# The first expert tile's row list built from the prefix sums, gate values and tile tables on GpSimd, the gates' list product between two expert products

## The edit

The change builds a second, small list product for the first tile alone. Its operands come straight from the prefix sums (`ps[:, 0, 0:NB]`, the positions inside expert 0) and from the mask `msum` of expert 0, so they need no list positions; its result gives `idx_g` and starts the first gather. VectorE forms these operands ahead of the list positions. The full lists follow, with the gates worked out before their operands. The four `lval` operations and the tile tables move from VectorE to GpSimd, where they stand in the queue between the first and the second gather (the table's reduction becomes four additions). The gates' list product moves on TensorE from ahead of the first transposes to between the gate product and the up product of the first tile. VectorE splits the first tile's transposed rows right after `ltok`, and the weight quarters after it. Nine `keep_busy` matmuls are added and six taken away.

```diff
@@ -173,8 +173,11 @@
     tchg = route("tchg", [P, 33])
     lemp = route("lemp", [P, 32])
     lrow = at("lrow", A3, [P, 2, NB, P], F32R)
+
+    lrow0 = at("lrow0", A0 + 8192, [P, NB, P], F32R)
+    lfrm0 = at("lfrm0", A0 + 2560, [P, NB, 32], F32R)
     lfrm = at("lfrm", A0 + 2048, [P, 2, NB, 32], F32R)
-    lval = at("lval", A0 + 2560, [P, 2, NB, 2, 32], F32R)
+    lval = at("lval", A0 + 9216, [P, 2, NB, 2, 32], F32R)
     leq = at("leq", A0 + 3584, [P, 2, NB, 32])
 
     NC = 4
@@ -339,6 +342,12 @@
         list_operands = sem("list_operands")
         list_mm = sem("list_mm")
         lists_ready = sem("lists_ready")
+        tincl_ready = sem("tincl_ready")
+        first_operands = sem("first_operands")
+        first_mm = sem("first_mm")
+        gates_split = sem("gates_split")
+        gate_values = sem("gate_values")
+        tiles_ready = sem("tiles_ready")
         we_landed = [[sem(f"we_landed{j}_{i}") for i in range(NC)] for j in range(3)]
         hi_ready = [sem(f"hi_ready{j}") for j in range(3)]
         lo_ready = [sem(f"lo_ready{j}") for j in range(3)]
@@ -619,6 +628,40 @@
 
             pool.wait_ge(first_index, 1)
             gather()
+
+            G = nc.gpsimd
+
+            def tile_tables():
+
+                pool.wait_ge(tincl_ready, 1)
+                step(G.tensor_tensor(tcmp[:], iota_row[:, 0:33].unsqueeze(2).to_broadcast([P, 33, NE]),
+                                     tincl[:].unsqueeze(1).to_broadcast([P, 33, NE]), ALU.subtract))
+                step(G.tensor_scalar(tcmp[:], tcmp[:], 0.0, None, ALU.is_ge))
+                for w in (8, 4, 2):
+                    step(G.tensor_tensor(tcmp[:, :, 0:w], tcmp[:, :, 0:w], tcmp[:, :, w:2 * w], ALU.add))
+                step(G.tensor_tensor(texp[:], tcmp[:, :, 0], tcmp[:, :, 1], ALU.add))
+                step(G.tensor_copy(texp_i[:], texp[:]))
+                step(G.tensor_tensor(tchg[:, 0:32], texp[:, 1:33], texp[:, 0:32], ALU.subtract))
+                step(G.tensor_scalar(tchg[:, 0:32], tchg[:, 0:32], 0.0, None, ALU.is_gt))
+                step(G.tensor_copy(tfirst_i[:, 1:32], tchg[:, 0:31]))
+                step(G.tensor_scalar(texp[:, 0:32], texp[:, 0:32], float(NE - 1), None, ALU.is_lt))
+                step(G.tensor_tensor(tchg[:, 0:32], tchg[:, 0:32], texp[:, 0:32], ALU.mult))
+                step(G.tensor_copy(tlast_i[:], tchg[:, 0:32]))
+                step(G.tensor_copy(tiles_i[:, 0:1], tincl[:, NE - 1:NE]))
+                G.tensor_scalar(tiles_i[:, 1:2], tincl[:, NE - 1:NE], -1.0, None, ALU.add).then_inc(tiles_ready, 1)
+
+            def gate_rows():
+
+                pool.wait_ge(gates_split, 1)
+                each = [P, NB, 32]
+                for j in range(2):
+                    pool.wait_ge(list_operands, j + 1)
+                    for half, part in enumerate((gates_hi, gates_lo)):
+                        G.tensor_tensor(lval[:, j, :, half, :], leq[:, j, :, :],
+                                        part[:, j, :].bitcast(F32).unsqueeze(2).to_broadcast(each), ALU.mult).then_inc(gate_values, 1)
+
+            gate_rows()
+            tile_tables()
             pool.wait_ge(lists_ready, 1)
             def next_rows(g):
 
@@ -644,7 +687,7 @@
             pool.wait_ge(gather_index, 1)
             gather()
             next_rows(2)
-            pool.wait_ge(lists_ready, 2)
+            pool.wait_ge(tiles_ready, 1)
             nt1 = pool.value_load(tiles_i[0:1, 1:2], min_val=NE - 1, max_val=MAX_TILES - 1)
             with pool.Fori(1, nt1) as g:
                 next_rows(g + 2)
@@ -917,7 +960,7 @@
             x_evac_halves(1)
             silu(0)
             x_evac_halves(2)
-            act.wait_ge(lists_ready, 2)
+            act.wait_ge(tiles_ready, 1)
             nt = act.value_load(tiles_i[0:1, 0:1], min_val=NE, max_val=MAX_TILES)
             with act.Fori(1, nt) as g:
                 e = act.value_load(texp_i[0:1, bass.ds(g, 1)], min_val=0, max_val=NE - 1)
@@ -1181,6 +1224,13 @@
                                 whi[NC * j + c][:].rearrange("p k n -> p (k n)").bitcast(F32),
                                 ALU.subtract).then_inc(lo_ready[j], 1)
 
+            def x_low_halves(count):
+                for s, (ready, done) in enumerate(((half_hi, half_lo), (mxt_evac, mxT_lo))):
+                    dve.wait_ge(ready, count)
+                    V.tensor_tensor(xTl[:, 4 * s:4 * s + 4, :].rearrange("p k n -> p (k n)"), ps[:, 2 + s, :],
+                                    xTh[:, 4 * s:4 * s + 4, :].rearrange("p k n -> p (k n)").bitcast(F32),
+                                    ALU.subtract).then_inc(done, 1)
+
             def logits_out(bb):
                 if bb == 0:
                     dve.wait_ge(br_landed, 128)
@@ -1253,11 +1303,17 @@
             V.tensor_tensor(edif[:], etop2[:], etop1[:], ALU.subtract).then_inc(route_max, 1)
 
             low(0, 0, 1)
+            step(V.tensor_tensor(lfrm0[:], msum[:, 0, :].unsqueeze(2).to_broadcast([P, NB, 32]),
+                                 tok1[:].unsqueeze(2).to_broadcast([P, NB, 32]), ALU.mult))
+            dve.wait_ge(prefix_done, 1)
+            V.tensor_tensor(lrow0[:], iota_row[:].unsqueeze(1).to_broadcast([P, NB, P]),
+                            ps[:, 0, 0:NB].unsqueeze(2).to_broadcast([P, NB, P]), ALU.is_equal).then_inc(first_operands, 1)
             dve.wait_ge(prefix_done, 2)
             step(V.tensor_tensor(tfull[:], ps[:, 1, 0:NE].unsqueeze(2).to_broadcast([P, NE, NB]),
                                  full[:].unsqueeze(1).to_broadcast([P, NE, NB]), ALU.is_gt))
             step(V.tensor_reduce(out=ntile[:], in_=tfull[:], axis=AX.X, op=ALU.add))
-            step(V.tensor_tensor_scan(tincl[:], ones[:, 0:NE], ntile[:], 0.0, ALU.mult, ALU.add))
+            V.tensor_tensor_scan(tincl[:], ones[:, 0:NE], ntile[:], 0.0, ALU.mult, ALU.add).then_inc(tincl_ready, 1)
+            dve.wait_ge(tincl_ready, 1)
             step(V.tensor_tensor(texcl[:], tincl[:], ntile[:], ALU.subtract))
 
             step(V.scalar_tensor_tensor(out=slotm[:], in0=texcl[:].unsqueeze(2).to_broadcast([P, NE, NB]), scalar=float(P),
@@ -1268,6 +1324,19 @@
             step(V.tensor_scalar(srow_i[:], slot_i[:], P - 1, None, ALU.bitwise_and))
             step(V.tensor_scalar(scol_i[:], slot_i[:], 7, None, ALU.logical_shift_right))
 
+            dve.wait_ge(first_mm, 1)
+            step(V.scalar_tensor_tensor(out=lemp[:, 0:1], in0=ps[:, 6, 0:1], scalar=0.0, in1=pad1[:, 0:1], op0=ALU.is_equal, op1=ALU.mult))
+            V.scalar_tensor_tensor(out=idx_g[:, 0:1], in0=ps[:, 6, 0:1], scalar=-1.0, in1=lemp[:, 0:1], op0=ALU.add,
+                                   op1=ALU.add).then_inc(first_index, 1)
+            dve.wait_ge(route_exp, 1)
+            step(V.tensor_reduce(out=gsum[:], in_=gexp[:], axis=AX.X, op=ALU.add))
+            step(V.tensor_scalar(esum[:], edif[:], 1.0, None, ALU.add))
+            step(V.tensor_tensor(gsum[:], gsum[:], esum[:], ALU.mult))
+            step(V.reciprocal(gates[:, 0, :], gsum[:]))
+            step(V.tensor_tensor(gates[:, 1, :], gates[:, 0, :], edif[:], ALU.mult))
+            step(V.tensor_copy(gates_hi[:], gates[:]))
+            V.tensor_tensor(gates_lo[:], gates[:], gates_hi[:].bitcast(F32), ALU.subtract).then_inc(gates_split, 1)
+
             each = [P, NB, 32]
             for j in range(2):
                 step(V.tensor_tensor(leq[:, j, :, :], iota_row[:, 0:32].unsqueeze(1).to_broadcast(each),
@@ -1276,44 +1345,21 @@
                 V.tensor_tensor(lrow[:, j, :, :], iota_row[:].unsqueeze(1).to_broadcast([P, NB, P]),
                                 srow_i[:, j, :].unsqueeze(2).to_broadcast([P, NB, P]), ALU.is_equal).then_inc(list_operands, 1)
 
-            dve.wait_ge(route_exp, 1)
-            step(V.tensor_reduce(out=gsum[:], in_=gexp[:], axis=AX.X, op=ALU.add))
-            step(V.tensor_scalar(esum[:], edif[:], 1.0, None, ALU.add))
-            step(V.tensor_tensor(gsum[:], gsum[:], esum[:], ALU.mult))
-            step(V.reciprocal(gates[:, 0, :], gsum[:]))
-            step(V.tensor_tensor(gates[:, 1, :], gates[:, 0, :], edif[:], ALU.mult))
-
             low(0, 1, 2)
+            dve.wait_ge(first_index, 1)
             dve.wait_ge(list_mm, 1)
             step(V.scalar_tensor_tensor(out=lemp[:], in0=ps[:, 4, 0:32], scalar=0.0, in1=pad1[:], op0=ALU.is_equal, op1=ALU.mult))
-            V.scalar_tensor_tensor(out=idx_g[:, 0:1], in0=ps[:, 4, 0:1], scalar=-1.0, in1=lemp[:, 0:1], op0=ALU.add,
-                                   op1=ALU.add).then_inc(first_index, 1)
             V.scalar_tensor_tensor(out=ltok[:], in0=ps[:, 4, 0:32], scalar=-1.0, in1=lemp[:], op0=ALU.add,
                                    op1=ALU.add).then_inc(lists_ready, 1)
-            step(V.tensor_copy(gates_hi[:], gates[:]))
-            step(V.tensor_tensor(gates_lo[:], gates[:], gates_hi[:].bitcast(F32), ALU.subtract))
-            for j in range(2):
-                for half, part in enumerate((gates_hi, gates_lo)):
```

(58 more changed lines are left out.)

## The program it belongs to

```python
def hier_moe(xt, w_rg, b_rg, w_re, b_re, w_g, w_u, w_d):
    xf = xt.astype(f32)
    p_group = jax.nn.softmax(xf @ w_rg + b_rg, axis=-1)
    g_gate, g_idx = lax.top_k(p_group, 1)
    e_logits = jnp.einsum('td,gde->tge', xf, w_re) + b_re
    sel = jnp.take_along_axis(e_logits, g_idx[:, :, None], axis=1)[:, 0]
    e_w, e_idx = lax.top_k(jax.nn.softmax(sel, axis=-1), 2)
    e_w = e_w / jnp.sum(e_w, axis=-1, keepdims=True)
    gates = g_gate * e_w
    expert_id = g_idx * EXPERTS_PER_GROUP + e_idx
    dense_gates = jnp.einsum('tk,tke->te', gates, jax.nn.one_hot(expert_id, N_EXPERTS, dtype=f32))
    y = jnp.zeros_like(xf)
    for e in range(N_EXPERTS):            # 16 experts, inner width 512
        hid = jax.nn.silu(xt @ w_g[e]) * (xt @ w_u[e])
        y = y + dense_gates[:, e:e + 1] * (hid @ w_d[e])
    return y
# around it: h = x + mixer(rmsnorm(x));  out = h + hier_moe(rmsnorm(h))
```

## Where the time went without the edit

| what | value |
|---|---|
| time, median of 3 runs | 985.29 us (982.76 to 987.43) |
| the profiled execution's own time | 981.41 us |
| its span in the profile | 979.4 us |
| TensorE busy / VectorE / ScalarE / GpSimd | 95% / 64% / 54% / 12% |
| last router value to first expert product (504.94 to 530.83 us) | 25.9 us |
| granted TensorE clock, 518.0 to 520.5 us | 0.98 |
| granted TensorE clock, 520.5 to 527.0 us | 0.50 |
| granted TensorE clock, 527.0 to 531.0 us | 0.55 |
| granted TensorE clock, 531.0 to 545.0 us | 1.00 |
| TensorE busy, 560 to 680 us | 120.0 of 120 us |

### Profiler output for the unedited kernel

The page is one execution under the profiler, slowest core; times in us unless marked ns, Lnnn a source line. Parts: engine busy times, 40 slices in busy tenths (PEclk is TensorE's granted clock), DMA queues, the critical chain, the costliest instruction groups (busy, mean ns, idle before and its releaser), DMA issues.

```text
span 979.4 us, 13576 instructions
## 1 busy us (share of the span) xinstructions
PE 926.3 (95%) x4511; PEld 760.6 (78%) x4512; DVE 631.0 (64%) x862; ACT 527.1 (54%) x768; POOL 116.1 (12%) x164
## 2 busy tenths in 40 slices
PE   4999999999999987999999999999999999999993
PEld 3877767776878876888888788888888888888882
DVE  6655557889749998333249665756576667767541
ACT  7366655333148887322243466656565656666531
POOL 1000000111200110200000121111211111211111
PEclk8999999999999998999997999999999999999998
DMA  8211111447849700443255697979899797979923
GB/s 253 65 44 44 44 43 57 127 129 187 224 128 243 159 2 1 172 151 110 106 203 202 201 364 223 343 247 322 278 287 352 236 360 219 359 237 339 284 44 43
DMA packets 92437, 181.87 MB, mean 186 GB/s; under 512 B 13765, under 2 KB 34290, under 8 KB 92402
## 3 DMA queue, kind: packets, MB, share of 16 engines
q1 hardware_dynamic: 82498, 146.80, 45.3%
q0 software_dynamic: 9904, 34.61, 14.2%
HBM read 150.98 MB, written 30.41 MB: 185 GB/s over the span
## 4 chain that ended last, share of the span: by engine, by line
PE 75%; DVE 12%; ACT 7%; issue 3%; DMA 2%; POOL 0%; SPq 0%; DVEq 0%; ACTq 0%; POOLq 0%
PE ps L1663 40%; PE ps L1396 10%; PE ps L1493 9%; PE ps L1477 5%; DVE rt L1064 4%; PE ps L1634 2%; ACT pr L834 2%; PE ps L1571 1%; DVE pr L1129 1%; PE ps L1527 1%; PE ps L1444 1%; PE ps L1670 1%; PE ps L1510 1%; DVE st_lo L1068 1%; PE ps L1541 1%
## 5 line engine op out<-in xcount | busy, mean ns | idle before, releaser
L1180 DVE TENSOR_TENSOR wlo<-raw,whi 128x1024 fp32r<-128x1024 f32 x192 | 225.3, 1221 | 49.8 <-ACT whi L880 47.3
L880 ACT ACTIVATE whi<-raw 128x1024 fp32r<-128x1024 f32 x192 | 196.0, 1056 | 34.4 <-PE ps L1663 24.1
L1663 PE MATMUL ps<-whi,xTh 128*128 128x512 f32 x384 | 153.6, 400 | 1.7 <-DVE xTl L1340 1.7
L1663 PE MATMUL ps<-whi,xTl 128*128 128x512 f32 x384 | 150.9, 393 | 0.0
L1663 PE MATMUL ps<-wlo,xTh 128*128 128x512 f32 x384 | 149.5, 389 | 0.0
L1396 PE MATMUL ps<-hnTh,wih 128*128 128x512 f32 x256 | 108.9, 425 | 0.0
L1396 PE MATMUL ps<-hnTl,wih 128*128 128x512 f32 x256 | 101.4, 396 | 0.0
L1396 PE MATMUL ps<-hnTh,wil 128*128 128x512 f32 x256 | 101.4, 396 | 0.0
L1663 PEld LDWEIGHTS ps<-whi,xTl 128*128 128x128 f32 x384 | 72.1, 188 | 17.0
L1663 PEld LDWEIGHTS ps<-whi,xTh 128*128 128x128 f32 x384 | 72.2, 188 | 16.1 <-issue 1.9
L1663 PEld LDWEIGHTS ps<-wlo,xTh 128*128 128x128 f32 x384 | 72.2, 188 | 15.2
(11 more groups left out here) (297 smaller groups left out, 1621.8 us busy)
## 6 DMA issues: line engine op xcount, KB each, us to landing
raw<-in_w_expert_gate SPq DMA_DIRECT2D x64, 512.0 KB, 5.5
raw<-in_w_expert_up SPq DMA_DIRECT2D x64, 512.0 KB, 6.0
raw<-in_w_expert_down SPq DMA_DIRECT2D x64, 512.0 KB, 10.4
wraw<-in_w_in SPq DMA_DIRECT2D x20, 512.0 KB, 4.7
qk_rows<-st_hi POOLq DMA_DIRECT2D x16, 256.0 KB, 2.4
qk_rows<-st_lo POOLq DMA_DIRECT2D x16, 256.0 KB, 3.4
qs<-qk_rows SPq DMA_DIRECT2D x8, 512.0 KB, 10.0
kh<-qk_rows SPq DMA_DIRECT2D x8, 512.0 KB, 11.9
```

Source lines behind the costliest of these rows:

```text
L880: A(whi[NC * j + c][:].rearrange("p k n -> p (k n)"), raw[:, j, c, :], ACT.Copy).then_inc(hi_ready[j], 1)
L1180: V.tensor_tensor(wlo[NC * j + c][:].rearrange("p k n -> p (k n)"), raw[:, j, c, :], whi[NC * j + c][:].rearrange("p k n -> p (k n)").bitc ...
L1663: last = mm_(ps[:, bank, :], lhs[a][:, n, :], rhs, start=(n == 0 and a == 0 and w is whi), stop=(n == (KD, KD, KE)[j] - 1 and a == 1))
```

## Timing with the edit

Run time stayed within half a per cent, up by 0.49%.

The changed kernel takes 989.06 us, the median of 20 runs (985.45 to 992.91), and the kernel before 983.60 us, the median of 20 runs (981.62 to 988.41). The ratio is 1.0049 with a 95% interval from 1.0036 to 1.0062: by it the change costs about 4.8 us; the two medians themselves lie 5.5 us apart.

What follows compares the result with a forecast made beforehand. One serial chain bounds it: list positions, list product, first gather, transposes, first expert product. 3.6 us gained, part given back (gates' product about 1.8 us), stated net gain 1.5 us; forecast 984.2 us, range 980.5 to 988.5.

Steps and rivals of the forecast that it cites:

- the gates' product: TensorE, between two expert products: 3.6 us at half clock, hidden by the gather before, now costs about 1.8 us at full clock.
- net gain: Whole kernel: 1.5 us stays after part of the first product's 3.6 us gain is given back.
- the length of GpSimd's work: GpSimd at about 2.7 ns per element: gate values and tables some 9 us; second gather lands near 538, wanted at 540.
- The named way to the other side: Half clock on first product adds 5 us, or GpSimd two-operand work costs twice; together about 989 us; slower by over 0.5%: 0.14.
- The prediction's rival: Same as the named way to the other side: second gather lands at 542, half clock adds 5 us, together about 989 us.
- The first index: First tile's list on VectorE: index at about 517.8 instead of 522.2 us, gather issued 4.4 us earlier.
- The first product: First expert product on TensorE: starts at about 527.2 instead of 530.8 us, 3.6 us gained.
- VectorE's nine quarters: VectorE's chain of nine weight quarters (10.3 us), less 4.9 us of work, with new waits: ends about 1 us earlier.

## Looking back

### Why the prediction was wrong

The prediction was 984.2 us (980.5 to 988.5) against the 985.29 us then measured. Its sum does not close: 3.6 us gained less 1.8 us for the gates' product is 1.8 us, it states a net gain of 1.5 us, and 984.2 us is a gain of 1.1 us. These tenths are not what failed. The kernel takes 989.06 us against 983.60 us before, ratio 1.0049 (1.0036 to 1.0062).

**The main cause.** The second tile's gather stands in GpSimd's queue behind the tile tables (expert, first or last of its expert, count), and the tables took GpSimd 15.4 us. The gather went out 31.0 us after the scan that ends the routing (19.8 before), TensorE stood idle for it for 6.2 us, and the second tile's first product started at 38.8 us instead of 33.9. With the tables alone put back on VectorE, where they take 3.2 us, the kernel took 984.08 us, ratio 0.9997 (0.9981 to 1.0012) to the kernel before: the loss is gone with them.

**The step that failed: the length of GpSimd's work.** The prediction gave gate values and tables together some 9 us, from 2.7 ns per element, and so had the second gather land 2 us before TensorE wanted it. They took 20.1 us (524.53 to 544.61 us), 1.2 us of waiting for operands among them, and the gather landed 6.2 us after TensorE wanted it. The rate per element was not far off: with VectorE idle a copy of the tables took 7.6 us, with 2.0 to 2.9 ns per element on the two largest operations. What was left out is that the two engines block each other. In the execution with that copy the first set of tables, beside VectorE's work, took 13.7 us. Beside VectorE's weight quarters (the low part of a quarter of an expert's weights), which read two tensors from SBUF, a GpSimd operation on 32 elements took 1.0 to 1.2 us, about the length of one quarter (1.22 us); in VectorE's pauses and beside its copies from PSUM the same kind took 0.2 to 0.3 us. When only VectorE's last four quarters were moved behind the splits of the second tile, with GpSimd's queue as it was, the last three operations ahead of the gather took 0.2 us each instead of 1.1 us, and the time was at ratio 1.0020 (1.0006 to 1.0034) instead of 1.0049. The Trainium skill says it in "SBUF — State Buffer", section "Who interferes with whom": "A DVE instruction with two SBUF inputs contends with a GpSimd instruction that reads SBUF", and whoever comes second waits until the other is done. By that rule a table operation beside the quarters waits one of them out, and the trace agrees in both directions: 4.45 instead of 1.64 us for three additions on GpSimd, and 7.0 instead of 5.8 us for five quarters on VectorE.

**The named way to the other side came out, by another road.** The prediction's rival had the second gather late through two-operand work at twice the cost, plus half clock on the first product, together 989 us. The work did take twice its time, but through blocking and not through the cost of the operations. Half clock came to the second tile's gate product: after the 6.2 us of idling the granted clock was 0.55 over the next stretch, and that product took 7.6 us instead of 5.6. The first tile's product ran at full clock in the profiled execution of the changed kernel. With the tables back on VectorE it began at half clock, and that cost it 1.2 us and not 5.

**Queue order and length both count.** With the second gather put ahead of the tables the kernel took 986.17 us, ratio 1.0020 (1.0004 to 1.0036). TensorE no longer waited for the rows. The tables ended at 544.66 us, and the second tile's product began 2.9 us later, 2.2 us after the last split of its rows. By the code every engine reads its loop bounds and tile entries in between; that this takes the time is argued and was not tried by itself.

**What was right, and where the early start went.** The first index was forecast 4.4 us earlier and came 4.7 us earlier (6.7 us instead of 11.4 after the scan). The first product was forecast 3.6 us earlier; it came 4.1 us earlier in the profiled execution, and 2.1 to 2.4 us earlier in those of the four kernels with the gather moved, the last quarters moved, the tables on VectorE or the copy at the end. The clock makes the difference: ahead of the first product it was granted at 1.00 in the changed kernel's execution (525.5 to 530.1 us) and at 0.50 in the one with the copy (524.4 to 529.4 us), and the transposes there took 1.97 us instead of 1.09. VectorE's nine quarters were forecast to end about 1 us earlier, and ended 29.9 us after the scan instead of 30.5. The gates' product between the expert products was priced at 1.8 us and took 1.9 us at full clock. The kernel with the tables on VectorE shows that nothing is left even without the blocking. It starts the first product 17.7 us after the scan instead of 20.1. Its gate product then takes 6.8 us (528.66 to 535.45), the first five matmuls at half clock, against 5.6 us for the same 24 matmuls before, and the gates' product delays the next by 1.7 us. So the second tile's transposes start at 31.8 us (31.2 before), and its first product at 34.8 us (33.9 before), behind VectorE's splits. The early list alone, in the old order, likewise changed nothing in the time: 983.63 us, ratio 1.0000 (0.9983 to 1.0017), with the first product 21.7 us after the scan, behind gate values and tables on VectorE.

**What stays open.** The profiled execution of the changed kernel lost 7.1 us from the scan on (4.9 up to the second tile's product, 2.0 by the clock), more than the 4.8 us by the ratio. How long the tables take differs between executions with the same GpSimd queue: 15.4 us in this one, 13.7 us in the one that had the copy at the end. In the latter TensorE ran at half clock ahead of the first product and so was later with the gates' product; VectorE waited 1.2 us for it, and five table operations in and just behind that pause took 0.2 to 0.3 us. Why the half-clock stretch falls earlier in one execution than in the other is open, and so is how many of the twenty runs (985.45 to 992.91 us) went either way.

### What to carry to other kernels

Before work is moved to an engine off the critical path, look at what already stands in that engine's queue behind it: here the next gather, whose rows TensorE wanted 11.5 us after the kernel before had sent it out (541.95 against 530.48 us). Price the moved work with the other engine's operations beside it, and not by the rate of a quiet stretch; the tables beside VectorE's two-input operations took 15.4 us instead of 7.6, and slowed VectorE as well. An early start of a first stage is worth only what the next join leaves of it, so follow it to the second stage's start before counting it.

### What the runs showed of the hardware

- GpSimd's operations on 32 elements in SBUF took 1.0 to 1.2 us beside VectorE's quarters, which have two SBUF inputs, instead of 0.2 to 0.3 us. VectorE waits as well: `lfrm`, the one-hot matrix times the row numbers, took 0.72 us instead of 0.42, and `lrow` 1.52 instead of 1.22 us, beside the first `lval` operations of GpSimd.
- Beside `lgate` (copied from PSUM) and `hid` (one input in PSUM) GpSimd's operations took their quiet time, 0.2 us.
- With the other engine idle, GpSimd needs 1.08 us for 528 elements in a `tensor_tensor` with broadcast inputs, where VectorE needs 0.70 us.
- With the gather ahead of the tables, 2.9 us lay between the end of the tables and the first product that hangs on a loop bound read from them (544.66 to 547.54 us), and 2.2 us between its last operand and the product.
- TensorE's clock was 1.00 (534 to 542 us) ahead of the 6.2 us idle time for the second gather and 0.55 (between the two levels of 1.2 and 2.4 GHz) in the 8 us stretch in which work resumed; the product there took 2.0 us longer.
